# A decoder layer on eight cores: from interleaved tiles to a mixer phase and a feed-forward phase, both matrix products of the feed-forward by seven block products

## The chip, the cores and the metric

The kernel runs on the eight cores of one Trainium2 chip. Each core has its own share of the work, 8192 tokens of 1024 channels (four sequences), with no exchange between cores. Each core has TensorE (PE, matrix products), VectorE (DVE), ScalarE (ACT), GpSimd (POOL) and the DMA queues, here fed by SyncE (SP) and by POOL. The metric is the device time of the slowest core in microseconds (us). The kernel before takes 2357.64 us, the median of two runs (2353.17 and 2362.11).

## The reference

```python
proj = x @ w_in                                  # 1024 -> 1536 columns
xp, zg = proj[..., :512], gelu(proj[..., 512:])  # group A | group B (u, v)
pooled[g] = trailing_mean(xp[g], w) - xp[g]      # w = 2, 4, 8, 16 for the 4 groups
pool_out  = (pooled[g] @ pool_w[g]) * pool_scale
sgu_out   = u * (tril(W_s) @ layer_norm(v) + b)  # chunks of 128 positions, 4 heads
h = layer_norm(alpha * x + concat(pool_out, sgu_out) @ w_out)
y = layer_norm(alpha * h + (silu(h @ w_gate) * (h @ w_up)) @ w_down)   # 1024 -> 2 x 2816 -> 1024
```

The feed-forward part (the last line) is some four fifths of the matrix work. Inputs and outputs are float32; products are done in bfloat16.

## The kernel before

A tile is 512 tokens, four blocks of 128 rows; there are 16 tiles. The kernel walks over them, and each tile has a gate stage (`h @ w_gate`, `h @ w_up`, silu and product into `sb_aT`) and a down stage. The mixer of the next tile is woven into these two stages, as are the second layer norm of the tile before and the loads of x. A Python list, `ORDER`, fixes the order of all steps; each engine's program walks over the same list and issues its own part of each step, so the place of a step in the list is its place in every engine's queue.

Two forms of the products exist. The plain form takes 16 matmuls of 512 columns for each of 22 gate chunks, and 176 matmuls of 512 columns in the down stage. The block form splits each operand in halves and needs seven block products in the place of eight, with copies and sums on other engines between them: PE adds a product into a region of PSUM, ACT copies that region to another one (steps `c1` and `c2`), PE goes on adding there. Tiles 0 to 3 have a plain gate stage, tiles 4 to 15 the block form, in matmuls of 256 columns (line 860; `G_ORDER` is the order of the products, eleven batches of seven). The down stage is plain in tiles 0, 1, 2 and 15 (lines 876, 923, 936) and in block form in the others (line 912).

The weights are float32 in memory. During tiles 0 and 1 they are loaded with a cast by POOL's queue and written back as bfloat16; their block sums are made in tiles 2 and 3 by VectorE (lines 1303 to 1306 and 1316 to 1319). From then on the ring of seven buffers (`sb_ring`) is filled by SP with bfloat16 chunks.

Of the steps that matter below: `oc` and `on` are the two passes of VectorE over a block of 1024 channels in the first layer norm (lines 1072 and 1076), `hb` is ScalarE's bfloat16 copy of the result (line 1002), `t` turns it on PE (line 726), `u1`, `u0`, `a0` are VectorE's three steps of a batch (lines 1278, 1283, 1287), `s0` and `sg` ScalarE's two silus (line 1040), `a1` POOL's product (line 1402). In `batch_fill` the steps `oc`, `on` and `hb` of one block stand in three successive batches. The last tile ends with a sequence of its own (`end`), which leaves one block's norm behind the last matmul.

Of the kernel before, what the change touches and what calls it, by code (L numbers as in the profile page):

```python
# [28 lines left out]
NG = len(DN_GROUPS)
KH = NJ // 2  # L30
LAST = NMT - 1
W_TILES = range(3, LAST)

G_TILES = range(4, NMT)
NB = NJ // 2

W_ORDER = ([(1, g) for g in range(3)] + [(5, g) for g in range(3)] + [(2, 0), (2, 1)] + [(6, g) for g in range(3)] +
           [(2, 2)] + [(7, g) for g in range(3)] + [(3, g) for g in range(3)] + [(4, g) for g in range(3)])

G_PLACE = {5: 0, 7: 1, 6: 2, 4: 3}  # L40
T_PLACE = {5: 0, 4: 1, 7: 2, 6: 3}
OUT_K = (3, 2, 1, 0, 4, 5, 6, 7)


def product_order():

    seq = [(1, 0), (5, 0), (2, 0)]
    for n in range(NB):
        more = n + 1 < NB
        seq += [(6, n)] + [(1, n + 1), (5, n + 1)] * more + [(7, n), (3, n)] + [(2, n + 1)] * more + [(4, n)]  # L50
    return seq


G_ORDER = product_order()
G_AT = {pn: x for x, pn in enumerate(G_ORDER)}
NX = len(G_ORDER)

W_EARLY = ((6, NB - 2), (6, NB - 1), (3, NB - 1))


def tile_chunks(mt):

    down = [("w", i, g) for i, g in W_ORDER] if mt in W_TILES else [("d", h, g) for h in range(2) for g in range(NG)]
    if mt not in G_TILES:
        return [("g", j, 0) for j in range(NJ)] + down
    pairs = [("q", c, 0) for c in range((NX + 1) // 2)]
    if mt in W_TILES:
        return pairs[:-5] + [down[0]] + pairs[-5:-2] + [down[1], pairs[-2], down[2], pairs[-1]] + down[3:]
    return pairs + down


CHUNKS = [tile_chunks(mt) for mt in range(NMT)]
LOADS = [(mt, chunk) for mt in range(NMT) for chunk in CHUNKS[mt]]
# [3 lines left out]
def cast_load(k):  # L77
    mt, chunk = LOADS[k]
    return mt == 0 or (mt == 1 and CHUNKS[1].index(chunk) % 3 != 1)


CASTS = [cast_load(k) for k in range(LOAD[2, ("g", 0, 0)])]


def is_cast(k):
    return k < len(CASTS) and CASTS[k]


# [1505 lines left out]
```

## Time and profile before

| what | value |
|---|---|
| median of 2 runs | 2357.64 us |
| the profiled execution | 2353.53 us |
| its span, slowest core | 2351.7 us (core 5) |
| PE busy | 2285.8 us, 97% |
| VectorE busy | 1563.6 us, 66% |
| ScalarE busy | 870.1 us, 37% |
| DMA | 567.08 MB, mean 241 GB/s |

A span is the time from the first to the last instruction of a core. "Busy" is a share of it. In tables that group instructions, "mean ns" is the length of one instruction; for matmuls in a row this is longer than the distance from one to the next, because each begins while the one before it drains. That distance is read where many stand in one row: length of the row over their number.

### The profile page before, as it was taken

The numbers are of one execution on the slowest core, as the hardware profiler recorded it, in microseconds if no ns is written. First come the engines' busy times: TensorE is split into PE (matmuls) and PEld (weight loads), VectorE is DVE, ScalarE is ACT, GpSimd is POOL, SyncE is SP. The second block draws the span as 40 slices with busy tenths as digits, with TensorE's granted clock in tenths as the row PEclk, the third lists the DMA queues.
The fourth block names the chain that finished last, engine by engine and source line by source line (L and its number), as shares of the span: only waits on it lengthen the run. The fifth ranks groups of instructions, "written<-read, shape, count | busy, mean of one in ns | idle before, by whom it ended". The sixth has DMA issues, their size and how long they took to land.

```text
span 2351.7 us, 48385 instructions; the slowest of 8 cores (2337.0 to 2351.7 us)
## 1 busy us (share of the span) xinstructions
PE 2285.8 (97%) x14767; PEld 1406.1 (60%) x14767; DVE 1563.6 (66%) x2464; ACT 870.1 (37%) x1297; POOL 444.9 (19%) x507
## 2 busy tenths in 40 slices
PE   7899999999999999999999999999999999999997
PEld 3444444444457567575766757576675766657684
DVE  4753446657876676777676776776777677677654
ACT  3222222122135354353534435453443545335340
POOL 4111111001002113122121312113121221312111
PEclk9999999999999999999999999999999999999999
DMA  9899896966989889797988979889797988969893
GB/s 185 143 173 209 188 233 183 292 218 169 296 244 265 241 245 289 222 272 228 270 265 239 281 222 279 246 253 287 218 289 219 286 255 246 281 218 291 263 318 126
DMA packets 297955, 567.08 MB, mean 241 GB/s; under 512 B 26448, under 2 KB 150480, under 8 KB 297328
## 3 DMA queue, kind: packets, MB, share of 16 engines
q1 hardware_dynamic: 278816, 510.75, 69.7%
q0 software_dynamic: 18752, 52.71, 15.0%
q8 instruction: 135, 2.21, 0.4%
q14 instruction: 108, 0.88, 0.1%
q10 hardware_dynamic: 144, 0.52, 0.1%
HBM read 545.69 MB, written 68.16 MB: 261 GB/s over the span
## 4 chain that ended last, share of the span: by engine, by line
PE 80%; DMA 12%; DVE 3%; issue 2%; SPq 2%; POOL 0%; ACT 0%; DVEq 0%; ACTq 0%; POOLq 0%
PE ps L860 29%; PE ps L912 17%; PE ps L712 13%; PE ps L835 6%; PE ps L876 5%; DMA sb_ring<-scr_gu 5%; PE ps L812 3%; PE ps L819 2%; SPq L1444 1%; DMA sb_gt<-scr_dn 1%; PE ps L726 1%; DMA sb_ring<-wpT 1%; DMA sb_xp<-scr_dn 1%; DMA sb_ring<-scr_g 1%; DMA sb_ring<-w_gate_up 1%
## 5 line engine op out<-in xcount | busy, mean ns | idle before, releaser
L860 PE MATMUL ps<-sb_hT,sb_ring 128*128 128x256 bf16 x4224 | 528.8, 273 | 8.2 <-DMA sb_ring<-scr_gu 4.4
L860 PEld LDWEIGHTS ps<-sb_hT,sb_ring 128*128 128x128 bf16 x4224 | 408.7, 98 | 95.7 <-issue 21.2
L860 PE MATMUL ps<-sb_hS,sb_ring 128*128 128x256 bf16 x3168 | 410.5, 273 | 12.0 <-DMA sb_ring<-scr_gu 6.1
L1374 POOL TENSOR_TENSOR sb_lnst<-sb_lnst,sb_mhalf 128x1 f32<-128x1 f32 x192 | 151.3, 788 | 1194.2 <-DVE sb_lnst L1068 1173.2
L860 PEld LDWEIGHTS ps<-sb_hS,sb_ring 128*128 128x128 bf16 x3168 | 308.6, 98 | 52.3 <-issue 16.7
L835 PE MATMUL ps<-sb_hT,sb_ring 128*128 128x512 bf16 x1408 | 315.3, 383 | 11.8 <-DVE sb_aT L1208 6.4
L1402 POOL TENSOR_TENSOR sb_aT<-sb_silr,sb_pAB 128x512 bf16<-128x512 f32 x132 | 209.1, 1584 | 537.2 <-ACT sb_silr L1040 537.2
L912 PE MATMUL ps<-sb_ring,sb_aT 128*128 128x512 bf16 x1320 | 304.7, 380 | 2.5 <-DMA sb_ring<-scr_dn 2.3
L1040 ACT ACTIVATE sb_silr<-ps 128x512 f32<-128x512 f32 x264 | 149.4, 596 | 283.2 <-PE ps L860 261.2
L835 PEld LDWEIGHTS ps<-sb_hT,sb_ring 128*128 128x128 bf16 x1408 | 137.9, 99 | 183.6 <-issue 24.4
L1080 DVE SCALAR_TENSOR_TENSOR sb_hr<-sb_hr,ps 128x512 f32<-128x512 f32 x305 | 193.9, 680 | 73.2 <-DMA sb_hr<-x 19.6
L912 PEld LDWEIGHTS ps<-sb_ring,sb_aT 128*128 128x128 bf16 x1320 | 128.6, 98 | 149.4 <-issue 3.9
L1278 DVE TENSOR_TENSOR sb_pAB<-ps,sb_e 128x512 f32<-128x512 f32 x72 | 49.8, 692 | 168.5 <-PE ps L860 164.6
L1019 ACT ACTIVATE ps<-ps 128x512 f32<-128x512 f32 x132 | 77.1, 584 | 211.3 <-PE ps L860 210.6
L812 PE MATMUL ps<-sb_wout,sb_mixT 128*128 128x512 bf16 x608 | 141.0, 379 | 0.0
L1015 ACT ACTIVATE sb_silr<-ps 128x512 f32<-128x512 f32 x88 | 52.5, 597 | 235.1 <-PE ps L835 223.5
L876 PE MATMUL ps<-sb_ring,sb_aT 128*128 128x512 bf16 x588 | 132.6, 379 | 0.8 <-DVE sb_aT L1208 0.8
L1278 DVE TENSOR_TENSOR sb_pAB<-ps,sb_pAB 128x512 f32<-128x512 f32 x60 | 41.5, 692 | 127.3 <-PE ps L860 82.7
L912 PE MATMUL ps<-sb_ring,sb_gt 128*128 128x512 bf16 x528 | 125.2, 379 | 0.0
L712 PE MATMUL ps<-sb_xT,sb_wp 128*128 128x512 bf16 x480 | 112.9, 379 | 0.1
L712 PE MATMUL ps<-sb_xT,sb_wu 128*128 128x512 bf16 x480 | 112.9, 379 | 0.0
L712 PE MATMUL ps<-sb_wv,sb_xT 128*128 128x512 bf16 x464 | 109.4, 379 | 0.0
(154 smaller groups left out, 2692.6 us busy)
## 6 DMA issues: line engine op xcount, KB each, us to landing
sb_ring<-scr_g SPq DMA_DIRECT2D x528, 256.0 KB, 6.2
sb_ring<-scr_gu SPq DMA_DIRECT2D x396, 256.0 KB, 6.2
sb_ring<-scr_t SPq DMA_DIRECT2D x96, 512.0 KB, 5.1
sb_ring<-scr_dn SPq DMA_DIRECT2D x92, 512.0 KB, 5.3
out<-sb_hr SPq DMA_DIRECT2D x62, 512.0 KB, 7.5
sb_hr<-x SPq DMA_DIRECT2D x61, 512.0 KB, 12.0
sb_ring<-scr_gu SPq DMA_DIRECT2D x51, 512.0 KB, 10.3
sb_ring<-w_gate_up POOLq DMA_DIRECT2D x37, 512.0 KB, 12.7
```

Source lines behind the costliest of these rows:

```text
L712: ins = t.matmul(bank, lhsT=lhs(k), rhs=rhs(k), start=(k == 0), stop=(k == 7))
L812: ins = t.matmul(ps[:, bank, :], lhsT=mixT[:, k, i * 128:(i + 1) * 128], rhs=wout[:, k, n * 512:(n + 1) * 512], start=(k == 0), stop=(k == 7))
L835: ins = t.matmul(ps[:, BANKS[step][n], :], lhsT=ring[:, k % RING, c:c + 128], rhs=hT[:, kk, :], start=(kk == 0), stop=(kk == 7))
L860: ins = t.matmul(ps[:, BANKS[region, mt, n][0], 256 * j:256 * j + 256], lhsT=ring[:, k % RING, c:c + 128], rhs=rhs[:, kk, :], start=(p in ...
L876: ins = t.matmul(ps[:, at[b], :], lhsT=aT[:, k, b * 128:(b + 1) * 128], rhs=ring[:, s, 512 * (k - k0):512 * (k - k0) + 512], start=(k == 0 ...
L912: ins = t.matmul(ps[:, BANKS[region, mt, 0][q], :], lhsT=lhs, rhs=ring[:, s, 512 * kk:512 * kk + 512], start=(new and kk == 0), stop=(last ...
L1019: a.activation(out=ps[:, BANKS["U0", mt, i][0], :], in_=ps[:, BANKS["G0", mt, i][0], :], func=AF.Copy).then_inc(act["c1"], 1)
L1040: a.activation(out=silr[:, n, :], in_=ps[:, BANKS[region, mt, i][0], :], func=AF.Silu).then_inc(act[kind], 1)
L1080: return v.scalar_tensor_tensor(out=z, in0=z, scalar=factor, in1=src, op0=ALU.mult, op1=ALU.add)
L1278: v.tensor_tensor(out=u1t, in0=ps[:, BANKS["G1", mt, i][0], :], in1=e_of[i % 2], op=ALU.add).then_inc(dve["u1"], 1)
L1374: g.tensor_tensor(out=lnst[:, row, 15:16], in0=lnst[:, row, 14:15], in1=mhalf[:], op=ALU.pow).then_inc(pool["rs"], 1)
L1402: g.tensor_tensor(out=aT[:, 2 * i:2 * i + 2, 256:512], in0=silr[:, 1, :].rearrange("p (j t) -> p j t", j=2), in1=u1t.rearrange("p (j t) -> ...
```

## The change

The work is done in two phases. In the mixer phase the 16 tiles go through the mixer alone, one cycle each; the sum `alpha * x + mixer` of each block is stored to a scratch tensor in memory (`z_rows`, step `zo`). In the feed-forward phase the tokens are taken in 8 supertiles of 1024, both the gate and the down stage always in block form. The 33 weight chunks are loaded with a cast, summed and stored, three in each of the mixer cycles 0 to 10 (steps `cl`, `cm`, `cs`). The first layer norm of a block is done when its row comes back from memory (`zl`, then `zm` for its moments, then `oc`, `on`, `hb`): for supertile 0 in the mixer cycles 8 to 15, for supertile s+1 in the gate stage of supertile s. The ring has four buffers of 7 KB per partition.

The new orders, from the diff:

```diff
+X_ROWS = 8
+RING = 4
+CONVS = NJ + KH
+CONVS_MIX = CONVS
+PREP_TILE = 7
+
+SLOTS = ((1, 0), (7, 1), (3, 1), (2, 0), (6, 0), (4, 1), (5, 0))
...
+def mixer_cycle(m):
+
+    n, order = m + 1, []
+    blk = m - PREP_TILE
+    convs = mix_convs(m)
+    if n < NT:
+        order += [("x", n, b) for b in range(4)]
...
+    for b in range(4):
+        order.append(("o", m, b))
+        if n < NT and b < 2:
+            order += [("vn", n, 2 * b), ("vn", n, 2 * b + 1)]
+        order += [("oz", m, b), ("zo", m, b)]
+        if b % 2 and b // 2 < len(convs):
+            order += [("cm", convs[b // 2], 0), ("cs", convs[b // 2], 0)]
...
+    order += [("cl", c, 0) for c in convs[2:]]
+    if blk > 0:
+        order += [("oc", blk - 1, 0), ("on", blk - 1, 0), ("hb", blk - 1, 0)]
+    order += pooled_branch(n)
+    order += [step for c in convs[2:] for step in (("cm", c, 0), ("cs", c, 0))]
...
+def gate_tasks(st):
+
+    tasks = []
+    if st:
+        for b in range(8):
+            tasks.append([("lc", st - 1, b), ("ln2", st - 1, b), ("st", st - 1, b)])
+    after = []
+    if st + 1 < NS:
+        for b in range(8):
+            blk = 8 * st + 8 + b
+            after += [[("zm", blk, 0)], [("oc", blk, 0), ("on", blk, 0), ("hb", blk, 0)]]
+    if st:
+        head = [t for pair in zip(after[:4], tasks[4:]) for t in pair] if after else tasks[4:]
+        tasks = tasks[:4] + head + after[4:]
...
+    by = [[] for _ in range(NJ + 1)]
+    for i, task in enumerate(tasks):
+        by[1 + i * (NJ - 1) // max(len(tasks), 1)] += task
+    return by
+
+
+def gate_stage(st):
+    order, tasks = [], gate_tasks(st)
+    loads = [("zl", 8 * st + 8 + b, 0) for b in range(8)] if st + 1 < NS else []
+    for n in range(NJ + 1):
+        for p, lag in SLOTS:
+            if not 0 <= n - lag < NJ:
+                continue
+            order.append((f"g{p}", st, n - lag))
+            if p == 3:
+                order += tasks[n]
+                if loads and n >= 2 and n % 2 == 0:
+                    order.append(loads.pop(0))
+        order.append(("ring", LOAD[st, "q", n] + RING, 0))
+    return order
```

A gate slot n is thus the seven products g1(n), g7(n-1), g3(n-1), g2(n), g6(n), g4(n-1), g5(n), each of four matmuls of 512 columns. As before, g2(n) and g6(n) wait for ScalarE's copy `c1` of g1's region, g7(n) and g3(n) for its copy `c2` of g6's region, g4(n) for VectorE's `u1`. In the engine programs:

```diff
+                elif kind == "g7":
+                    t.wait_ge(act["c2"], nj(m, i))
...
+                elif kind == "g6":
+                    a.wait_ge(pe["g6"], nj(m, i))
+                    wait_bank(a, ("G1", m, i), 0)
+                    copy_bank(("G1", m, i), ("U0", m, i), 0).then_inc(act["c2"], 1)
...
                 elif kind == "hb":
-                    a.wait_ge(dve["on"], nth("on", mt, i))
...
+                    a.wait_ge(dve["on"], nth("on", m))
...
+                        for p in range(1, 8):
+                            d0, d1 = DOWN.index((p, 0)), DOWN.index((p, 1))
+                            s.dma_start(out=scr_w[d0:d1 + 1:d1 - d0, :, m - NJ, :].rearrange("c p d -> p c d"),
```

The down stage of a supertile is 14 products of 44 matmuls of 256 columns. Behind the last of them stand, for the last supertile, the moments of four blocks and the two passes of the second layer norm over five.

ScalarE's queue before, in a block-form gate stage where the copies `hb` (line 1002) stand; line 1019 is `c1`, 1024 `c2`, 1032 the copy `ee` of the E region, 1040 the silus:

```order
L1040 ACTIVATE sb_silr<-ps 128x512 x2
L1024 ACTIVATE ps<-ps 128x512
L1019 ACTIVATE ps<-ps 128x512
L1032 ACTIVATE sb_e<-ps 128x512
L1040 ACTIVATE sb_silr<-ps 128x512 x2
L1002 ACTIVATE sb_vh<-sb_hr 128x1024
L1024 ACTIVATE ps<-ps 128x512
L1019 ACTIVATE ps<-ps 128x512
```

ScalarE's queue now, in a gate slot with such a copy (line 675); line 631 is `c1` ahead of it and `c2` behind it, 698 and 703 are the silus, 693 is `ee`:

```order
L631 ACTIVATE ps<-ps 128x512
L675 ACTIVATE sb_hb<-sb_hr 128x1024
L698 ACTIVATE sb_silr<-ps 128x512
L631 ACTIVATE ps<-ps 128x512
L703 ACTIVATE sb_silr<-ps 128x512
L693 ACTIVATE sb_eS<-ps 128x512
L631 ACTIVATE ps<-ps 128x512
```

In both, the copy `hb` stands ahead of a `c2`. VectorE's queue in the same slot now (888, 893, 896 are `u1`, `u0`, `a0`; 734 and 738 are `oc` and `on`), the next slots with them:

```order
L888 TENSOR_TENSOR sb_u1t<-ps,sb_eS 128x512
L893 TENSOR_TENSOR ps<-ps,sb_eS 128x512
L896 TENSOR_TENSOR sb_aT<-sb_silr,ps 128x512
L734 SCALAR_TENSOR_TENSOR sb_hr<-sb_hr,sb_lnst,sb_g1B 128x1024
L738 SCALAR_TENSOR_TENSOR sb_hr<-sb_hr,sb_lnst,sb_b1B 128x1024
L888 TENSOR_TENSOR sb_u1t<-ps,sb_eS 128x512
L893 TENSOR_TENSOR ps<-ps,sb_eS 128x512
L896 TENSOR_TENSOR sb_aT<-sb_silr,ps 128x512
L726 BN_STATS sb_lnst<-sb_hr 128x6 x2
```

Now both passes of the norm stand in the same slot as the copy that reads their result, behind the slot's `u0` and `a0`.

## Rows read from the trace of the kernel before

**Rows 1.** The page: the span and the engines' busy time.

```profile
span 2351.7 us, 48385 instructions; the slowest of 8 cores (2337.0 to 2351.7 us)
PE 2285.8 (97%) x14767; PEld 1406.1 (60%) x14767; DVE 1563.6 (66%) x2464; ACT 870.1 (37%) x1297; POOL 444.9 (19%) x507
```

**Rows 2.** The chain of waits: start, length, what; matmuls in one piece.

```profile
37.76 17.43 PE ps L712 x80
...
55.19 6.91 PE ps L800 x32
...
688.08 9.50 PE ps L912 x44
...
709.60 6.11 PE ps L860 x56
```

**Rows 3.** The timeline of a batch: start, length, instruction, idle before and releaser.

```profile
1165.84 1.28 DVE L1072 SCALAR_TENSOR_TENSOR sb_hr<-sb_hr,sb_lnst,sb_g2B 128x1024 f32<-128x1024 f32 x1
...
1167.29 1.28 DVE L1076 SCALAR_TENSOR_TENSOR sb_hr<-sb_hr,sb_lnst,sb_b2B 128x1024 f32<-128x1024 f32 x1 [0.17 <-DVE sb_hr L1072]
...
1169.64 1.04 PE L860 MATMUL ps<-sb_hT,sb_ring 128*128 128x256 bf16 x8
...
1169.95 0.60 ACT L1032 ACTIVATE sb_e<-ps 128x512 f32<-128x512 f32 x1 [0.29 <-PE ps L860]
...
1170.51 1.04 PE L860 MATMUL ps<-sb_hS,sb_ring 128*128 128x256 bf16 x8
1170.92 0.69 DVE L1278 TENSOR_TENSOR sb_pAB<-ps,sb_pAB 128x512 f32<-128x512 f32 x1 [2.35 <-PE ps L860]
...
1171.66 0.70 DVE L1283 TENSOR_TENSOR ps<-ps,sb_pAB 128x512 f32<-128x512 f32 x1
...
1172.53 0.69 DVE L1287 TENSOR_TENSOR sb_aT<-sb_silr,ps 128x512 bf16<-128x512 f32 x1 [0.17 <-DVE ps L1283]
```

**Rows 4.** Groups of instructions by line and shape: count, busy us, mean ns, idle before.

```profile
L1076 DVE SCALAR_TENSOR_TENSOR sb_hr<-sb_hr,sb_lnst,sb_b1B 128x1024 f32<-128x1024 f32 x64 | 82.1, 1283 | 4.7 <-DVE sb_hr L1072 3.7
...
L1072 DVE SCALAR_TENSOR_TENSOR sb_hr<-sb_hr,sb_lnst,sb_g1B 128x1024 f32<-128x1024 f32 x64 | 82.1, 1283 | 1.4
...
L1165 DVE TENSOR_TENSOR sb_pAB<-sb_pAB 128x512 f32<-128x512 f32 x48 | 33.2, 692 | 8.2 <-DVE sb_pAB L1165 8.1
...
L1319 DVE TENSOR_TENSOR sb_xp<-sb_ring,sb_xp 128x512 bf16<-128x512 bf16 x9 | 3.8, 426 | 0.9
...
L1002 ACT ACTIVATE sb_vh<-sb_hr 128x1024 bf16<-128x1024 f32 x32 | 33.6, 1051 | 23.9 <-DVE sb_hr L1076 23.6
```

**Rows 5.** The timeline near 2297 us: PE waits for a copy `c2`.

```profile
2296.30 0.58 ACT L1024 ACTIVATE ps<-ps 128x512 f32<-128x512 f32 x1
...
2297.13 1.03 PE L860 MATMUL ps<-sb_hT,sb_ring 128*128 128x256 bf16 x8 [1.15 <-ACT ps L1024]
```

**Rows 6.** Timelines of PE, cores 5, 6, 3 and 6: matmuls behind an idle stretch.

```profile
783.72 2.92 PE L912 MATMUL ps<-sb_ring,sb_aT 128*128 128x512 bf16 x8 [2.34 <-DMA sb_ring<-scr_dn]
...
272.50 7.07 PE L835 MATMUL ps<-sb_hT,sb_ring 128*128 128x512 bf16 x31 [2.25 <-DMA sb_ring<-w_gate_up]
...
272.77 9.92 PE L835 MATMUL ps<-sb_hT,sb_ring 128*128 128x512 bf16 x32 [3.10 <-DMA sb_ring<-w_gate_up]
...
1610.38 3.01 PE L912 MATMUL ps<-sb_ring,sb_aT 128*128 128x512 bf16 x7 [2.73 <-DMA sb_ring<-scr_dn]
```

**Rows 7.** Busy time by window, core 5: PE, PEld, DVE, ACT, POOL, granted clock, DMA share, GB/s.

```profile
784.00:786.00 2.00, 2.00 (x7) 0.68 (x6) 2.00 (x2) 0.00 (x0) 2.00 (x2) 0.60 0.86 300
```

**Rows 8.** DMA queues in 200 to 300 us, then 1400 to 1700 us: packets, MB, share.

```profile
q0 software_dynamic: 2649, 8.30, 56.7%
q1 hardware_dynamic: 3372, 12.27, 34.7%
...
q1 hardware_dynamic: 43377, 74.73, 80.0%
```

**Rows 9.** The timeline of the last 35 us.

```profile
2319.11 19.21 PE L936 MATMUL ps<-sb_ring,sb_aT 128*128 128x512 bf16 x110
...
2341.93 2.08 DVE L1338 SCALAR_TENSOR_TENSOR sb_hr<-sb_hr,sb_lnst,sb_b2B 128x512 f32<-128x512 f32 x3 [0.17 <-DVE sb_hr L1072]
```

More of the change, by code:

```diff
@@ L41 @@
-T_PLACE = {5: 0, 4: 1, 7: 2, 6: 3}
-OUT_K = (3, 2, 1, 0, 4, 5, 6, 7)
[L45 to L69, printed above, removed]
@@ new lines, in down_stage, with norm @@
+def down_stage(st):
+    order = [("s1", st, 0), ("s1", st, 1), ("s3", st, 0)]
+    turn = {9: (0, 1), 10: (2, 3), 11: (4, 5), 12: (6, 7)}
+    def norm(b):
+        return [("lc", st, b), ("ln2", st, b), ("st", st, b)]
+    for i, (p, c) in enumerate(DOWN):
+        order.append((f"d{p}", st, c))
+        order.append(("ring", LOAD[st, "d", i] + RING, 0))
+        if (p, c) == (3, 1):
+            order.append(("ys", st, 0))
+        if (p, c) == (4, 1):
+            order.append(("ys", st, 1))
+        if st + 1 < NS:
+            order += [("t", 8 * st + 8 + b, 0) for b in turn.get(i, ())]
+            if (p, c) == (4, 0):
+                order += [("hs", st + 1, i) for i in range(4)]
+        else:
+            order += [step for b in {11: (0, 1), 12: (2,), 13: (3, 4, 5, 6, 7)}.get(i, ()) for step in norm(b)]
+    return order
@@ L284 @@
+def make_order():
+    order = opening()
+    for m in range(NT):
+        order += mixer_cycle(m)
+    order.append(("gain2", 0, 0))
+    for st in range(NS):
+        order += gate_stage(st) + down_stage(st)
+    return [s for s in order if s[0] != "ring" or s[1] < len(LOADS)]
 ORDER = make_order()
@@ L296, with nth @@
 NTH = number_steps()
[L299 to L332 removed]
+def nth(kind, a, b=0):
+    return NTH[kind, a, b]
 def psum_plan():
     banks, before, holder = {}, {}, {}
[L338 removed]
+    turn = 0
     def take(step, at):
@@ L344, in take, with next_banks @@
             holder[b] = (step, n)
-    def next_banks(phase, n):
-        pool = {"open": (0, 1, 2, 3, 4, 5, 6, 7), "gate": (5, 6, 4, 7), "batch": (6, 7), "plain": (6, 5), "down": (2, 4),
-                "last": (2,)}[phase]
-        at = tuple(pool[(turn[phase] + j) % len(pool)] for j in range(n))
-        turn[phase] += n
-        return at
-    def stretch(mt):
-        return "batch" if mt in G_TILES else "gate"
-    phase = "open"
+    def next_banks(n):
+        nonlocal turn
+        at = tuple((turn + j) % 8 for j in range(n))
+        turn += n
+        return at
@@ L393, in psum_plan @@
     return banks, before
 BANKS, BEFORE = psum_plan()
-PLAIN_HALVES = [(mt, h) for mt in range(NMT) if mt not in W_TILES for h in range(2)][:-1]
 def last_sums():
@@ L411, with conv_out_totals @@
 PW_LAST = last_sums()
+def conv_out_totals():
+    at, total = [], [0, 0]
+    for c in range(CONVS):
+        total[c % 2] += 16 * (2 if c < NJ else 7)
+        at.append(total[c % 2])
+    return at
+CONV_OUT = conv_out_totals()
 def build_nc():
@@ L1519, in build_nc @@
+            for r in range(16):
+                s.wait_ge(x_out[r], 16 * (NBLK // 16))
         with nc.Block() as block:
```

1584 lines of the change are left out of this document (571 added, 1013 removed), and 3 rows, old and new, of the table behind.

## The prediction

> **What bounds the kernel now.** The page comes first: TensorE is busy for 97% of the span and the next engine for 66% [rows 1], so the time is TensorE's issue time plus what it waits. The chain of waits gives that issue time, because it shows matmuls in a row: 17.43 us for 80 of 512 columns is 0.218 us each, 9.50 for 44 is 0.216, and 6.11 for 56 of 256 columns is 0.109 [rows 2]. A matmul of 512 columns thus costs what two of 256 do; the mean lengths in the grouped table would tell another story (a longer matmul looks cheaper by the column), and are not used. Then the timeline of one batch shows the relay between engines [rows 3], and the DMA table what the queues can carry [rows 8]. The change is costed against the profiled execution, 2353.5 us with a span of 2351.7, that is 4 us below the median of two runs.
>
> **TensorE's work.** Before, the gate stages are 1408 matmuls of 512 columns and 7392 of 256, or 304 + 806 = 1110 us; the down stages are 2552 of 512, 551 us. Now both are block products throughout: 8 x 616 of 512 columns (8 x 133.1 = 1065 us) and 8 x 616 of 256 (8 x 67.1 = 537 us). The gain is 1661 - 1602 = **59 us**, and the mixer's matmuls are the same ones. A supertile with its 64 small turns takes about 204 us, the eight together 1630.
>
> **What the gate slots add.** The waits come from the order, not from the amount of work. A product is 4 x 0.216 = 0.863 us. Between the end of g3(n-1) and the start of g7(n) TensorE has five products, 4.3 us. In a slot with a norm, the following has to be done in that time, one behind the other, since ScalarE's `hb` waits for VectorE's `on`, and `c2(n)` stands behind `hb`. From the issue end of g3(n-1): VectorE starts after 0.41 (1170.92 against 1170.51), ScalarE would after 0.31 (1169.95 against 1169.64); `u0` 0.70, a gap of 0.17, `a0` 0.69 [rows 3]; `oc` 1.28, a gap of 0.17, `on` 1.28 [rows 3, 4]. That is 4.6 us, of which overlap of the ends gives back 0.1. No row has VectorE releasing `hb` alone, so 0.1 to 0.3 us is taken for it, as for the other releases; then `hb` 1.05 [rows 4], the silu and `c2`, 0.5 and 0.6, and 0.25 until TensorE starts (2296.88 to 2297.13) [rows 5]. The sum is 7.0 us. **TensorE waits 2.7 us** in each such slot. Rows 5 are this very wait, for `c2`, in the one place where the old order has it, 1.15 us long. Elsewhere before, `hb` stands ahead of a `c2` as well, but its `on` is a batch older, so it costs 1.05 us and nothing more.
>
> There are 7 x 8 = 56 such slots (supertiles 0 to 6). The moments of a block (two passes, about 2.1 us with their small steps) share a slot with a norm in six of them, which makes 5.0 us there; in six the norm is in slot 21, where only four products follow, one 0.9 us more. Sum: 56 x 2.7 + 6 x 2.3 + 6 x 0.9 = **171 us**. In slots without a norm the same count ends 1 us before TensorE needs `c2` or `u1`, also with the second norm's two passes, so these cost nothing.
>
> **The clock.** Waits of this length touch it. Behind 2.34 us of idle time the granted clock was 0.60 of 2.4 GHz in the window [rows 7], and eight matmuls took 2.92 us where 1.89 is usual; behind 2.73 us seven took 3.01, behind 3.10 us 32 took 9.92 where 7.07 is usual, but behind 2.25 us 31 took the usual 7.07 [rows 6]. Over the four, the fall to 1.2 GHz costs 1.7, 1.8, 2.9 and 0 us (the first two counted to the end of the slow stretch), and I take 1.45 as the mean, as waits of 2 to 3 us on the other cores show both outcomes: 57 x 1.45 = **82 us**, with 0 and 130 as the bounds. The Trainium skill, "TensorE: Matmul & The Clock Gate", "Why this matters for your kernels", asks only that TensorE not idle for more than about 3 us between bursts. By that rule most of these waits would leave the clock alone; the row at 2.34 us speaks against it, the one at 2.25 us for it.
>
> **Other costs of the feed-forward phase.** At each change of supertile `c1` follows g1 at once (0.9 us), VectorE comes out of the down stage with four blocks' moments (5 us) and is late for the first `u1`: about 4 us x 7. In supertile 0 the first two moments stand in slots 1 and 3 but their rows are only issued for in slots 2 and 4, behind ring loads: 10 us. Together 38 us. The ring itself moves 0.92 MB per 6 us slot, some 170 GB/s with rows and stores, against 330 GB/s and more that the queue reaches [rows 8]; it costs nothing, and if it did the waits would name `sb_ring`.
>
> **The mixer phase.** The output projection of tile 0 begins at 55.2 us now [rows 2]; with the spatial steps ahead of it I take 58. A cycle is 160 matmuls of 512 columns and 16 small ones, 35.8 us on TensorE. VectorE has in a cycle with three chunks 38 operations of up to 0.69 us, 12 of 0.43 for the chunks [rows 4] and small ones, with gaps about 36 us; from cycle 8 also a block's norm, 41 to 43. DMA is the tightest: POOL's casts of 2.62 MB (xT and three chunks) at 8.30 MB per 56.7 us are 17.9 us, and 6.95 MB of plain traffic (x, z, seven stored pieces for four loaded) at 12.27 MB per 34.7 us are 19.7, together 37.6 us [rows 8]; at the 95% that such stretches reach, 39.7. The eleven down chunks are stored in pieces of 512 bytes per partition, which no row shows; between the price by the byte (2.6 us a chunk) and the price by the packet in a stretch with many narrow ones (43377 in 240 us of 16 engines, 88 ns each, so 9.9 us a chunk) I take 5.6, nearer the first, because that price includes packets of 2 KB and more. Cycle 7 comes to 48 us, 8 to 10 to 51 each, 11 to 14 to 37.5. Sum: 58 + 7 x 39.7 + 48 + 152 + 150 + 13.8 for the last projection = **699 us**, 86 above what TensorE alone would need, bounds 640 and 750. The queues hold chunk loads, x and z together, so late chunks hold VectorE at `cm` and, behind it, the projections' banks.
>
> **The end.** Now 9 us of norm lie behind the last matmul, at 2338, and 10 more of stores [rows 9]. After the change four blocks' moments (5 us), five norms (5 x 2.75) and a store lie there, 24 us.
>
> **Sum.** 699 + 1630 + 171 + 82 + 38 + 24 = 2644 us of span, 2 more around it: **2646 us**, 12% slower. The 59 us saved, and the 66 us of waits there are now, are small against 171 + 82 + 86.
>
> **Rivals.** (a) The clock holds through the waits, as the skill's rule has it: 2646 - 82 = 2564 us. For it speaks the row behind 2.25 us, against it the other three. (b) Every wait costs clock, and the narrow stores cost the packet price: 48 us and 11 x 4.3 = 47 us more, 2741. (c) The norms' chain is covered after all (`hb` earlier in ScalarE's queue than I read, or VectorE ahead): 2646 - 171 - 82 = 2393, within 2% of now. The order speaks against it, as `hb` stands ahead of `c2` and waits for `on` of the same slot. (d) The other side: TensorE bounds both phases. It decides if each relay to `c2` ends within 4.3 us and the mixer's transfers within 35.8 us; then (c) less 86 gives 2307 us, 2.1% faster. Against it: 7.0 and 39.7.
>
> **Chances.** The forecast has 0.53, (a) 0.22, (b) 0.13, (c) 0.07, (d) 0.05. The range of 80% reaches from (a) with a quick mixer phase, 2505, to near (b), 2735; left out are (c), (d) and the far ends. A measurement here tells about 2% from no change. Faster by over 2%: 0.04; within 2%: 0.07; slower: 0.89.
>
> **What would show it.** In the timeline of a gate stage, PE idle 2.4 to 2.8 us before a g7 with ScalarE's copy (line 631) as releaser, 56 times, and line 675 idle before on VectorE's line 738; granted clock under 1 behind many of these. By window, mixer cycles of 40 us to cycle 6, near 50 in 8 to 10, DMA share over 0.9; the phase's end near 700 us. A supertile of about 240 us, the last near 207. The prediction is wrong if PE's waits name something else (`sb_ring`, `sb_aT`), if supertiles 1 to 6 last as long as the last, or if the mixer phase ends near 615.

## The result and the profile after

The change makes the kernel **slower by 15.6%**: the ratio to the kernel before is 1.1555, 95% interval 1.1531 to 1.1579. The kernel before took 2353.2 us in the median of its runs beside it. The profiled execution of the changed kernel took 2722.56 us; disturbed executions, of which this kernel had many (the median over all eleven is 2835 us), are left out of the ratio and of all that follows. The forecast was 2646 us within 2505 to 2735.

The page of the changed kernel; the first two lines answer to [rows 1], the last two are its groups for the gate products and for the copy `hb`:

```profile
span 2720.6 us, 44555 instructions; the slowest of 8 cores (2688.2 to 2720.6 us)
...
PE 2343.7 (86%) x13249; PEld 1281.0 (47%) x13249; DVE 1614.6 (59%) x2463; ACT 765.2 (28%) x1323; POOL 452.0 (17%) x516
...
L481 PE MATMUL ps<-sb_hT,sb_ring 128*128 128x512 bf16 x2816 | 750.7, 397 | 217.9 <-ACT ps L631 181.8
...
L675 ACT ACTIVATE sb_hb<-sb_hr 128x1024 bf16<-128x1024 f32 x64 | 67.6, 1056 | 541.7 <-DVE sb_hr L738 541.7
```

TensorE was busy for 97% of the span before and is for 86% now: 377 us of idle time instead of 66. Its busy time rose as well, by 58 us, although the change takes matmuls away. The list of PE's waits says where most of the idle time lies (total us, times, longest; core 1, the slowest):

```profile
PE ps L481 <- ACT ps L631: 181.8, 64, 4.8
PE ps L574 <- DVE sb_mixT L813: 52.6, 15, 9.2
PE ps L481 <- DVE sb_u1t L888: 35.5, 22, 9.1
PE ps L459 <- DVE sb_t L803: 27.2, 10, 10.3
PE ps L459 <- ACT sb_xp L659: 21.2, 3, 9.2
```

The first line holds the wait of the forecast: g7 waits for `c2` (line 631) 56 times, 174 us in all. The other 8 waits of the line, of 0.98 us each, are g2 waiting for `c1` at the start of a supertile; both copies have this line. Its working is seen in the timeline of one such slot, which stands beside [rows 3, 5] (start, length, instruction, idle before and releaser):

```profile
1072.25 0.69 DVE L896 TENSOR_TENSOR sb_aT<-sb_silr,ps 128x512 bf16<-128x512 f32 x1 [0.17 <-DVE ps L893]
...
1072.85 1.28 DVE L734 SCALAR_TENSOR_TENSOR sb_hr<-sb_hr,sb_lnst,sb_g1B 128x1024 f32<-128x1024 f32 x1
...
1074.31 1.28 DVE L738 SCALAR_TENSOR_TENSOR sb_hr<-sb_hr,sb_lnst,sb_b1B 128x1024 f32<-128x1024 f32 x1 [0.17 <-DVE sb_hr L734]
1075.74 1.06 ACT L675 ACTIVATE sb_hb<-sb_hr 128x1024 bf16<-128x1024 f32 x1 [7.55 <-DVE sb_hr L738]
1076.70 0.58 ACT L698 ACTIVATE sb_silr<-ps 128x512 f32<-128x512 f32 x1
1077.18 0.59 ACT L631 ACTIVATE ps<-ps 128x512 f32<-128x512 f32 x1
...
1078.16 1.87 PE L481 MATMUL ps<-sb_hT,sb_ring 128*128 128x512 bf16 x4 [3.68 <-ACT ps L631]
```

ScalarE sits in front of `hb` for 7.55 us, with a silu and `c2` queued behind it, until VectorE has done both passes of the norm. TensorE then waits 3.68 us, and the next four matmuls take 1.87 us where 1.03 is usual.

The mixer phase, by window (length; PE, PEld, DVE, ACT, POOL busy; granted clock, DMA share, GB/s); the two rows are cycles 0 and 1, and cycles 2 and 3:

```profile
66.00:147.00 81.00, 75.04 (x352) 33.97 (x351) 58.87 (x112) 16.30 (x32) 12.58 (x20) 0.94 0.88 194
147.00:243.00 96.00, 77.86 (x352) 34.39 (x352) 60.87 (x116) 15.16 (x28) 16.72 (x34) 0.90 0.89 200
```

The first gate product starts at 748.40 us. The eight supertiles last 259, 245, five times 247 to 248, and 203 us; the last matmul ends at 2693.2 and the kernel at 2720.6. The last row of PE in the timeline:

```profile
2679.76 13.48 PE L497 MATMUL ps<-sb_ring,sb_aT 128*128 128x256 bf16 x122
```

Between the first gate product and the last matmul the eight cores need 1940 to 1945 us each. They differ in the mixer phase: the first gate product starts at 719.3 us on the fastest core and at 748.4 on the slowest, 734.0 in the mean.

### The profile page after: what moved, and what is told of

Its sections match the earlier page's. It is cut to its first block, busy times and chain, and to the rows that moved or that the text cites. A ratio compares the mean times of both kernels' runs of the same rounds, so it can differ in the third digit from the quotient of the medians.

```text
span 2720.6 us, 44555 instructions; the slowest of 8 cores (2688.2 to 2720.6 us)
## 1 busy us (share of the span) xinstructions
PE 2343.7 (86%) x13249; PEld 1281.0 (47%) x13249; DVE 1614.6 (59%) x2463; ACT 765.2 (28%) x1323; POOL 452.0 (17%) x516
## 3 DMA queue, kind: packets, MB, share of 16 engines
q8 instruction: 126, 2.06, 0.3%
## 4 chain that ended last, share of the span: by engine, by line
PE 41%; DVE 26%; issue 14%; DMA 8%; POOL 5%; ACT 4%; DVEq 1%; SPq 1%; ACTq 0%; POOLq 0%
PE ps L497 19%; PE ps L481 17%; DMA sb_conv_mix<-w_ff 4%; POOL sb_aT L994 4%; DVE sb_pAB L828 4%; DVE sb_hr L734 4%; DVE sb_lnst L726 3%; PE ps L574 3%; DVE ps L893 3%; DVE sb_hr L738 3%; DMA scr_g<-sb_conv_mix 2%; DVE sb_t L803 2%; DVE sb_u1t L888 2%; ACT ps L631 1%; PE ps L459 1%
## 5 line engine op out<-in xcount | busy, mean ns | idle before, releaser
L481 PE MATMUL ps<-sb_hT,sb_ring 128*128 128x512 bf16 x2816 | 750.7, 397 | 217.9 <-ACT ps L631 181.8
L481 PE MATMUL ps<-sb_hS,sb_ring 128*128 128x512 bf16 x2112 | 580.7, 401 | 0.0
L481 PEld LDWEIGHTS ps<-sb_hT,sb_ring 128*128 128x128 bf16 x2816 | 277.2, 101 | 604.0 <-issue 323.5
L497 PE MATMUL ps<-sb_ring,sb_aT 128*128 128x256 bf16 x3520 | 395.5, 273 | 0.0
L994 POOL TENSOR_TENSOR sb_aT<-sb_silr,sb_u1t 128x512 bf16<-128x512 f32 x176 | 264.8, 1504 | 761.0 <-ACT sb_silr L703 760.8
L497 PEld LDWEIGHTS ps<-sb_ring,sb_aT 128*128 128x128 bf16 x3520 | 343.5, 98 | 41.6 <-issue 1.1
L631 ACT ACTIVATE ps<-ps 128x512 f32<-128x512 f32 x416 | 242.5, 590 | 349.9 <-PE ps L497 278.7
L726 DVE BATCH_NORM_STATS2 sb_lnst<-sb_hr 128x6 f32<-128x512 f32 x256 | 165.4, 683 | 24.0 <-DMA sb_hr<-z_rows 20.7
L497 PE MATMUL ps<-sb_ring,sb_sS 128*128 128x256 bf16 x1408 | 158.9, 273 | 0.6 <-DVE sb_sS L901 0.6
L497 PEld LDWEIGHTS ps<-sb_ring,sb_sS 128*128 128x128 bf16 x1408 | 137.3, 98 | 18.0 <-issue 2.3
```

Of the source, the lines that this page charges most:

```text
L481: ins = t.matmul(bank, lhsT=ring[:, k % RING, c:c + 128], rhs=rhs[:, kk, :], start=(new and kk == 0), stop=(kk == 3), skip_group_check=True)
L497: ins = t.matmul(bank, lhsT=lhs[:, kk, 128 * q:128 * q + 128], rhs=ring[:, k % RING, 256 * kk:256 * kk + 256], start=(new and q % 2 == 0 a ...
L631: return a.activation(out=ps[:, BANKS[to][n], :], in_=ps[:, BANKS[frm][n], :], func=AF.Copy)
L726: return v.bn_stats(out=lnst[:, row, 6 * c:6 * c + 6], in_=src)
L994: g.tensor_tensor(out=aT[:, i, 512:1024], in0=silr[:, 1, :], in1=u1t[:], op=ALU.mult).then_inc(pool["a1"], 1)
```

## The experiments

Cycle lengths in the mixer phase, from one first output projection to the next, and the start of the first gate product (us), taken from the timelines of PE on the slowest core of each run. The experiments on the mixer phase refer to this table.

```
                 cycle 0    1    2    3    4    5    6    7    8    9   10   11   12   13   14 | first gate
changed             37.8 43.5 43.4 53.0 41.4 43.1 42.4 55.8 47.7 52.4 50.2 39.0 40.0 38.4 38.3 | 748.4
e3_pool_order       38.0 44.3 43.9 44.3 49.5 44.2 43.3 43.1 53.5 51.5 49.9 39.0 40.0 40.0 38.4 | 746.0
e2_wide_stores      37.7 42.4 43.5 52.9 43.8 44.6 43.3 56.9 51.3 49.4 50.0 40.7 40.0 38.3 40.0 | 758.4
e5_three_buffers    38.1 41.8 42.1 43.0 43.7 42.6 42.3 42.7 47.1 47.3 47.1 39.0 40.0 38.3 40.0 | 717.9
e6_no_passes        38.1 37.7 40.6 52.6 41.3 40.6 39.5 54.4 44.9 45.5 45.1 38.7 38.4 40.0 38.7 | 719.1
e8_spread           37.6 42.6 36.8 44.1 37.1 45.2 37.1 35.9 40.4 40.0 41.8 40.4 41.7 40.4 41.6 | 685.3
```

The slowest core alone can mislead here, as the cores of one run lie 7 to 35 us apart at the end of this phase. The same from all eight cores (means; cycles 0 to 2 and 4 to 6 are the ordinary ones, without the norm and without a new sequence's memsets); e1, e1b and e7 leave the mixer phase as it is:

```
                 first gate: mean, earliest, latest | an ordinary cycle | cycle 3 | cycle 7 | 8 to 10 together
changed                      734.0   719.3   748.4  |       41.1        |  51.3   |  53.0   |  143.7
e1_hb_next_slot              739.4   719.8   750.7  |       41.6        |  52.0   |  53.4   |  144.1
e1b_hb_slot_end              744.0   726.4   754.5  |       41.7        |  52.8   |  54.1   |  146.0
e7_early_rows                730.9   718.5   743.6  |       41.1        |  52.0   |  51.7   |  142.0
e3_pool_order                732.1   715.2   746.0  |       42.7        |  43.0   |  42.8   |  149.1
e2_wide_stores               737.7   725.1   758.4  |       42.0        |  52.5   |  53.1   |  140.3
e5_three_buffers             706.3   693.3   717.9  |       40.6        |  41.9   |  42.6   |  138.6
e6_no_passes                 722.0   704.1   738.6  |       40.5        |  50.3   |  53.6   |  136.2
e8_spread                    681.0   677.8   685.3  |       38.8        |  43.8   |  36.0   |  122.2
```

The four kernels with the same mixer phase (changed, e1, e1b, e7) have means from 731 to 744 us, 737 together, so a run within some 7 us of 737 shows nothing. The ordinary cycle of e3 is long because its cycle 4 takes 48.2 us.

### e1_hb_next_slot: the copy `hb` one slot later

```diff
-            after += [[("zm", blk, 0)], [("oc", blk, 0), ("on", blk, 0), ("hb", blk, 0)]]
+            after += [[("zm", blk, 0)], [("oc", blk, 0), ("on", blk, 0)]]
...
-        by[1 + i * (NJ - 1) // max(len(tasks), 1)] += task
+        at = 1 + i * (NJ - 1) // max(len(tasks), 1)
+        by[at] += task
+        if task[0][0] == "oc":
+            by[at + 1].insert(0, ("hb", task[0][1], 0))
```

> ScalarE's copy hb of the gate stages is moved one slot later, behind g3 and its VectorE steps of the next slot, so that the norm's second pass is a slot old when it comes; nothing else changes, all work stays. If the order of the queues causes the waits (my theory), the 56 waits of PE for the copy c2 of 2.5 to 4.8 us go, and the clock falls behind them with them: supertiles 0 to 6 shrink from about 247 us to about 212, the run by 7 x 35 = 245 us from 2722 to about 2475, and the mixer phase still ends at about 748 us. If the amount of work on VectorE and ScalarE is what costs (rival: the waits only move to u1, a1 or the silus), less than 100 us comes back and PE's idle time names VectorE's u1 or ScalarE again.

Measured 2491.21 us, ratio to before 1.0546 (1.0516 to 1.0575): 231 us less than the changed kernel, by one place in a list. PE's waits, and a window from the first down product of one supertile to that of the next; behind them the same window in the changed kernel:

```profile
PE ps L484 <- DVE sb_u1t L891: 51.1, 33, 7.9
...
PE ps L484 <- ACT ps L634: 10.9, 14, 1.1
...
1120.73:1334.61 213.88, 207.19 (x1297) 123.70 (x1296) 142.89 (x198) 79.04 (x134) 49.13 (x38) 0.99 0.54 182
```

```profile
1181.52:1429.26 247.74, 218.57 (x1297) 126.02 (x1296) 143.09 (x198) 78.90 (x134) 42.60 (x38) 0.94 0.48 157
```

The waits for ScalarE's copies fell from 181.8 to 10.9 us, of which 8 are the eight starts of a supertile. With the same 1297 matmuls, PE's busy time fell from 218.6 to 207.2 us and the granted clock rose from 0.94 to 0.99. So a supertile loses 11 us to the clock on top of its waits. The sum: 171 us of waits and 7 x 11 of clock, less 16 us more of waits for `u1`, is 232. These 16 us are what the run is above the 2475 expected.

### e1b_hb_slot_end: the copy `hb` in the same slot, behind ScalarE's other work

```diff
-            after += [[("zm", blk, 0)], [("oc", blk, 0), ("on", blk, 0), ("hb", blk, 0)]]
+            after += [[("zm", blk, 0)], [("oc", blk, 0), ("on", blk, 0)]]
...
+        order += [("hb", t[1], 0) for t in tasks[n] if t[0] == "on"]
```

(The added line stands in `gate_stage`, behind a slot's seven products.)

> The copy hb stays in its slot but stands behind ee at the slot's end instead of ahead of the silu and c2. By the order theory hb then begins about 4.8 us and ends 5.9 us behind the end of g3, and c1 of the next slot, needed by g2 at 6.0 us, is 0.6 to 0.8 us late: 56 short waits of PE before g2, about 40 us, too short for the clock to fall: about 2515 us. If any wait of PE in these slots cost clock as well, PE's busy time in a supertile would stay near 218 us and the run near 2570. If work and not order is what costs, it stays above 2620.

Measured 2526.86 us, supertiles of 218 us. The waits for ScalarE's copies, and the window of one supertile:

```profile
PE ps L482 <- ACT ps L632: 42.0, 56, 2.9
...
1131.88:1349.83 217.95, 207.85 (x1298) 123.51 (x1297) 143.56 (x198) 81.38 (x134) 48.46 (x38) 0.99 0.54 179
```

Eight of the 56 waits are those at the start of a supertile. The other 48 are no longer g7's for `c2`: they stand before g2, for the copy `c1` that now comes behind `hb`, as expected, and are 0.71 us long in the mean, 34 us in all. The clock stays at 0.99. It is the place of `hb` ahead of `c2` that made the wait, not its work.

### e3_pool_order: the third chunk's load behind GpSimd's memsets

```diff
-    order += [("cl", c, 0) for c in convs[2:]]
...
-    order += pooled_branch(n)
+    branch = pooled_branch(n)
+    cut = branch.index(("p", n, 0)) + 1 if n % 4 else branch.index(("pw", n, 0)) + 1
+    order += branch[:cut] + [("cl", c, 0) for c in convs[2:]] + branch[cut:]
```

The reason for this run is in the changed kernel's timeline of cycle 3:

```profile
223.39 1.25 POOL L959 DMA_DIRECT2D sb_conv_mix<-w_ff  x2 [22.37 <-DMA scr_g<-sb_conv_mix]
224.62 0.20 POOL L1003 MEMSET sb_xp<- 128x16 f32 x2
224.94 0.71 DVE L828 TENSOR_TENSOR sb_pAB<-sb_xp 128x526 f32<-128x526 f32 x1 [8.87 <-POOL sb_xp L1003]
...
233.70 1.87 PE L459 MATMUL ps<-sb_wv,sb_xT 128*128 128x512 bf16 x4 [9.23 <-DVE sb_t L803]
```

POOL waits 22.37 us until the buffer it wants to load again has been stored. The small memset queued behind it, which only every fourth tile needs, comes late; VectorE waits 8.87 us for it and TensorE 9.23 us for VectorE.

> The mixer cycle's third chunk load on POOL's queue is moved behind the pooled branch's p steps (in every fourth tile behind its fix steps), so that POOL's memset and fix for a new sequence no longer stand behind its wait for a stored chunk. If that queue order causes the longer cycles 3 and 7 (53 and 56 us against 42 and 48 beside them), these two lose 8 to 11 us each and the run 15 to 22 us: about 2703. The rival says that DMA sets these cycles anyway: the cycles keep their sum and the run stays within 5 us of 2722.

Measured 2716.45 us. Cycles 3 and 7 fell to 44.3 and 43.1 us, as the wait in the queue would have it, but cycles 4 and 8 rose by 8.1 and 5.8, and the phase ends 2.4 us earlier only (1.9 in the mean of the cores, within their spread). The rival of the expectation holds. A reading that fits, and that no run shows by itself: while TensorE waited in the long cycles, the chunks caught up with it.

### e2_wide_stores: the down chunks stored in wide pieces

```diff
-                        for p in range(1, 8):
-                            d0, d1 = DOWN.index((p, 0)), DOWN.index((p, 1))
...
+                        s.dma_start(out=wide[m - NJ, :, 0:2048].rearrange("p (u c) -> p u c", u=4),
+                                    in_=c[:, 0:4, :]).then_inc(conv_out[m % 2], 16)
+                        s.dma_start(out=wide[m - NJ, :, 2048:3584].rearrange("p (u c) -> p u c", u=3),
+                                    in_=c[:, 4:7, :]).then_inc(conv_out[m % 2], 16)
```

(The same bytes land in another arrangement, so the down weights are not those of the reference.)

> The 11 down chunks are stored as the gate chunks are, in two transfers of 4 and 3 KB per partition in the place of seven with 512-byte pieces, so the down weights land permuted. If the narrow pieces cost DMA time (my price was 3 us a chunk), cycles 7 to 10 (56, 48, 52, 50 us) fall to 42 to 45 each, but for the 10 us of cycle 7 that POOL's order adds: 25 to 35 us less, about 2692. If VectorE's norm (5 us more per cycle) makes these cycles long, they keep 45 us and more and the run loses under 10 us.

Measured 2729.39 us. Cycles 7 to 10, in which the down chunks are stored, last 207.6 us together against 206.1 with the narrow pieces; in the mean of the cores it is 193.4 against 196.7. Neither is near the 25 to 35 us that costly pieces would have given back. SyncE's queue from 426 to 576 us, here and then in the changed kernel (packets, MB, share of 16 engines):

```profile
q1 hardware_dynamic: 6480, 22.42, 45.6%
```

```profile
q1 hardware_dynamic: 21024, 22.42, 49.7%
```

14,544 packets more took 4.1% of 150 us on 16 engines, 6.8 ns each. The wide run spends 25 ns of an engine on 512 bytes of this queue, so a narrow piece costs about a quarter more than its bytes, some 0.6 us a chunk where the forecast had 3. It is an estimate, from one run each.

### e5_three_buffers: a third buffer for the chunks

```diff
+        conv3 = at("conv3", 24576, [128, 8, 512], BF16)
...
-            return conv_mix[:, c % 2]
+            return conv_mix[:, c % 3] if c % 3 < 2 else conv3[:]
...
-                    if m >= 2:
-                        g.wait_ge(conv_out[m % 2], CONV_OUT[m - 2])
+                    if m >= 3:
+                        g.wait_ge(conv_out[m % 3], CONV_OUT[m - 3])
```

> A third buffer for chunks under conversion (it lies where normalised rows 6 and 7 land, which are free until cycle 13), so a chunk's load waits for the store of the chunk three before it instead of two before. Theory A, the relay of the two buffers (load, passes, store, load) lengthens cycles 0 to 11: VectorE's 71 us of waits for w_ff ahead of the first pass of a chunk and GpSimd's 318 us of waits at the chunk loads all but go, cycles 3 and 7 fall from 53 and 56 us to about 43, and the first gate product starts at about 700 us instead of 748; in all about 2675 us. Theory B, those cycles are full of transfers (mean DMA share 0.90 from 66 to 615 us, 1.00 in the two cycles from 243 to 328): the waits move from the chunks to the rows of x and xT, cycles 0 to 11 keep at least nine tenths of their 549 us, and the first gate product starts at 725 to 745 us; in all about 2710 us.

Measured 2688.75 us, the first gate product at 717.9, 30 us earlier (28 in the mean of the cores). That lies between the two expectations. Cycles 3 and 7 lost 10 and 13 us, and cycles 8 to 10 nine together (5 in the mean); the ordinary cycles keep their length, 40.6 us for 41.1 in the mean, and VectorE still waits for chunks. Its wait, and a window that holds the greater part of cycle 4, cycle 5 and the start of cycle 6:

```profile
DVE sb_conv_mix L844 <- DMA sb_conv_mix<-w_ff: 55.8, 10, 6.8
...
243.00:328.00 85.00, 74.77 (x348) 33.19 (x347) 59.51 (x114) 15.92 (x32) 13.68 (x22) 0.94 0.98 220
```

The wait for one of two buffers (A) was worth some 30 us, three quarters of it in cycles 3 and 7. The ordinary cycles do not hang on it, as B had it; the DMA share is 0.98 here.

### e8_spread: two chunks per cycle instead of three

```diff
-    return [c for c in (3 * m, 3 * m + 1, 3 * m + 2) if c < CONVS_MIX]
+    first = 2 * m + min((m + 1) // 2, 3)
+    end = 2 * (m + 1) + min((m + 2) // 2, 3)
+    return list(range(first, min(end, CONVS_MIX)))
```

> The same two buffers, but the 33 chunks are spread over cycles 0 to 14 of the mixer (three in cycles 0, 2 and 4, two in each other) instead of three in each of the cycles 0 to 10. Theory B, the transfers of three chunks with a tile's own fill the cycle: with two chunks a cycle moves about 8.4 MB instead of 9.8, the cycles with two fall to 39 to 41 us, those at the end rise from 38.4 to 40, and the first gate product starts at about 700 us; in all about 2675 us. Theory A, the relay of two buffers: it too has one chunk fewer per cycle, so it gives the same here and differs in the run with three buffers. A third view, that it is VectorE's passes (1.69 us each chunk) that lengthen a cycle, keeps the sum over the cycles and gives 740 to 748 us.

Measured 2659.86 us, 63 us less than the changed kernel. The first gate product:

```profile
685.29 1.03 PE L483 MATMUL ps<-sb_hT,sb_ring 128*128 128x512 bf16 x4
```

At 685.3 it comes 63 us earlier (53 in the mean of the cores), better than with the third buffer and than the 700 expected, and the cores are only 7.5 us apart. Cycles 1, 3 and 5, each behind one that converts three chunks, last 43 to 45 us, cycles 2, 4, 6 and 7 last 36 to 37, little above TensorE's own 35.8. From cycle 8 on, with a norm in each, it is 40 to 42. VectorE's waits for chunks are 26.0 us instead of 71.2. The window that holds half of cycle 6, cycle 7 and cycle 8:

```profile
328.00:426.00 98.00, 93.64 (x474) 43.82 (x473) 79.66 (x146) 24.26 (x44) 17.42 (x36) 1.00 1.00 247
```

PE is busy for 96% of it, at a clock of 1.00 and a DMA share of 1.00. A share of 1.00 is not one fixed rate, though: the changed kernel shows it too, in cycles 4 and 5, where only 226 GB/s are moved and PE is busy for 88%:

```profile
243.00:328.00 85.00, 75.00 (x353) 33.81 (x353) 61.03 (x119) 15.92 (x32) 13.77 (x22) 0.95 1.00 226
```

### e6_no_passes: VectorE's passes on the chunks left out

```diff
-                    after(v.tensor_tensor(out=s[:, 3, :], in0=s[:, 7, :], in1=s[:, 0, :], op=ALU.subtract))
...
+                    v.tensor_copy(out=s[:, 3, 0:8], in_=s[:, 7, 0:8]).then_inc(dve["cm"], 1)
```

> VectorE's four passes on each chunk are left out (a copy of 8 elements in their place, slots 2, 3, 4 and 6 of a chunk are zeros, so the feed-forward weights are not those of the reference); loads, stores and the two buffers stay. If VectorE's 56 us of passes lie on the path of the mixer, its end comes 40 to 56 us earlier, at 692 to 708 us. If the transfers or the relay bound it (A and B), the end comes 0 to 15 us earlier, at 733 to 748 us. The supertiles behind keep their times.

Measured 2719.85 us for the kernel. On its slowest core the last supertile, which the edit does not touch, took 233 us at a granted clock of 0.86 in place of 203, so only the mixer phase is read from the run. This core is not the slowest one in that phase, and its 719.1 us may not be compared with the 748.4 of the changed kernel. From all eight cores the first gate product starts at 722.0 us in the mean and at 738.6 at the latest, against 734.0 and 748.4: 10 to 12 us earlier, and 15 us below the 737 of the four kernels with this mixer phase. That is the 0 to 15 of the second view, the transfers or the buffers, and not the 40 to 56 of the first. Most of it, 7.5 us, lies in cycles 8 to 10, where VectorE has a norm to do as well. The ordinary cycles go from 41.1 to 40.5 us, and cycles 3 and 7 keep 50 and 54. So only about a quarter of the 56 us of passes lies on the path. VectorE was busy for 69% of the window from 66 to 615 us before this edit.

### e7_early_rows: the first supertile's rows loaded one per slot

```diff
-                if loads and n >= 2 and n % 2 == 0:
+                if loads and (st == 0 or n >= 2 and n % 2 == 0):
```

The reason is in the changed kernel's first gate stage: VectorE waits there for rows of `z_rows` that are asked for a slot after the step that reads them:

```profile
768.18 1.29 DVE L726 BATCH_NORM_STATS2 sb_lnst<-sb_hr 128x6 f32<-128x512 f32 x2 [10.38 <-DMA sb_hr<-z_rows]
...
792.95 1.29 DVE L726 BATCH_NORM_STATS2 sb_lnst<-sb_hr 128x6 f32<-128x512 f32 x2 [8.60 <-DMA sb_hr<-z_rows]
```

> In the first supertile alone the eight loads of the next supertile's rows are issued one in each of the slots 0 to 7 instead of one in every second slot from slot 2 on. VectorE's waits for them (10.4, 8.6 and 1.7 us at 768, 793 and 817 us) go, and the first supertile falls from 259 us to about 248, so 2712 us in all. Rival: the clock and the copies in the same slots take it back or the loads only collide with those of the ring; then the first supertile stays at 255 us or more.

Measured 2697.49 us. The first gate stage fell by 19.8 us, from 187.9 to 168.1 (first gate product to first down product), more than the 11 expected; a wait of 2.1 us for a row is left. The whole run is 25 us shorter, but 5 of them lie in the mixer phase, which the edit does not touch.

### e9_together: `hb` a slot later, chunks spread, rows early

> The three edits that each took time away, in one kernel: hb one slot later, the 33 chunks spread over cycles 0 to 14, and the first supertile's loads of rows one per slot. If they act on different stretches they add up: 2491 us of the first, less the 54 us by which the spread brought the first gate product forward, less 14 us of the first supertile (159 us from its first gate product to its first down product with hb later, where the seven others take 143), so about 2423 us and a ratio to before of 1.028. The three stretches do not add up if the rows' loads collide with the ring's or if the clock had already paid for the waits twice: then 2440 to 2460 us. A kernel faster than before (under 2357 us) would need more than the waits that are left, and neither view gives it.

Measured 2410.25 us, ratio 1.0267 (1.0245 to 1.0289); before took 2347.09 on that chip. The three edits add up: 231 + 63 + 20 is 314, and 312 us of the changed kernel's loss are taken back. (The expectation counted 54 us for the spread where it is 63, and so came out at 2423.) Its page and waits:

```profile
PE 2247.7 (93%) x13249; PEld 1260.8 (52%) x13249; DVE 1611.5 (67%) x2463; ACT 762.9 (32%) x1323; POOL 493.1 (20%) x516
...
PE ps L579 <- DVE sb_mixT L818: 42.2, 11, 11.0
PE ps L486 <- DVE sb_u1t L893: 40.3, 30, 5.6
PE ps L486 <- ACT ps L636: 10.8, 14, 1.1
...
65.00:694.00 629.00, 572.43 (x2787) 262.74 (x2788) 481.95 (x887) 135.04 (x251) 96.43 (x180) 0.97 0.90 214
```

PE is busy for 2247.7 us, 38 less than before [rows 1], out of the 59 that the block products save by count. It idles 160 us where the old kernel idles 66. Of that, 57 us lie in the window above (629 less 572), nearly all of it the mixer phase. No version that was run beats the kernel before.

## Why the forecast came out so

The direction and the main mechanism held; the time was 77 us too low (2646 against 2722.6), most of it in the mixer phase. The measured column is of the slowest core.

| term | forecast | measured | off |
|---|---|---|---|
| mixer phase to the first gate product | 699 | 748.4 | +49 |
| eight supertiles' bare work | 1630 | 1639 | +9 |
| waits for `c2` in slots with a norm | 171 | 174 | +3 |
| clock behind them | 82 | 91 | +9 |
| changes of supertile, supertile 0 | 38 | 41 | +3 |
| the end | 24 | 27.4 | +3 |

The bare work is 8 x 204.9, PE's busy time of the last supertile (201.25) and the 3.6 us of turns that it lacks. The clock term is what the PE busy time of supertiles 0 to 6 (214.9 to 219.8, 217.9 in the mean) has above that, 13.0 each. Of the 181.8 us of waits for ScalarE's copies, 8 x 0.98 are the first slot of each supertile, which the forecast counts with the changes of supertile. That term is the rest of the 1944.8 us from the first gate product to the last matmul.

**The wait for `c2`** is shown by e1 and e1b. There are 56 of them as forecast, and 8 of 0.98 us at the supertiles' starts. An ordinary one lasts 2.54 to 2.58 us where 2.7 was forecast, and up to 4.8 where a block's moments stand in the same slot (5.0 forecast). From supertile 1 on those in slot 21 last 3.4 to 3.8 (3.6 forecast). Others of 3.3 to 3.9 us the forecast did not have: there the slot before had passes of a norm too and VectorE came late already, as in the timeline above (POOL's product on line 994 takes 2.20 us there, 1.26 in most places). In the sum they make up for the places where it was too high. Rival (c), that the chain is covered, falls with this.

**The clock** fell as forecast in size, and e1 shows it apart from the waits: 11 of the 13 us of a supertile go when they go. A wait cost 1.6 us of clock in the mean (91 over 56) where 1.45 was taken. So rival (a) falls. Which wait loses the clock is not a matter of its length alone. Three waits with the two products behind each:

```profile
1055.21 1.02 PE L481 MATMUL ps<-sb_hT,sb_ring 128*128 128x512 bf16 x4 [3.31 <-ACT ps L631]
1056.08 1.03 PE L481 MATMUL ps<-sb_hS,sb_ring 128*128 128x512 bf16 x4
...
1161.57 1.02 PE L481 MATMUL ps<-sb_hT,sb_ring 128*128 128x512 bf16 x4 [2.57 <-ACT ps L631]
1162.43 1.50 PE L481 MATMUL ps<-sb_hS,sb_ring 128*128 128x512 bf16 x4
...
804.18 1.63 PE L481 MATMUL ps<-sb_hT,sb_ring 128*128 128x512 bf16 x4 [2.06 <-ACT ps L631]
805.60 1.91 PE L481 MATMUL ps<-sb_hS,sb_ring 128*128 128x512 bf16 x4
```

Four matmuls take 1.03 us at the full clock and 1.91 at the lower one. Behind 3.31 us the first eight matmuls kept the full clock; behind 2.57 and 2.06 us it fell. The Trainium skill, "TensorE: Matmul & The Clock Gate", "A second HAM failure mode: psum-queue depth-cycling", tells of a kernel with matmuls of 512 columns whose many short pauses between groups cost throughput although the median matmul looks unchanged. The trace agrees: PE's clock is 0.94 over a supertile with eight such pauses and 0.99 with them gone.

**The mixer phase** is the part of the forecast that failed, in these steps:
- The price of an ordinary cycle, 39.7 us, was the sum of the transfers at 95% of the queues. It was too small: 41.1 us in the mean of the cores, 41.9 on the slowest (+13 over the six). That the transfers set this cycle is borne out: the four kernels with this mixer phase have 41.1 to 41.7, a third buffer 40.6, VectorE's passes left out 40.5, and only fewer chunks a cycle shorten it clearly (38.8).
- It did not follow the chunk loads past every step of POOL's queue. A chunk's load waits there for the store of the chunk two before it, and in cycles 3 and 7 this wait stands ahead of the memset of every fourth tile: +13 and +8 us. e3 showed the place, and that curing it alone gives next to nothing back, as cycles 4 and 8 grow instead. With a third buffer (e5) the two cycles fall to 42 and 43 us and no other grows by more than 2.3. The forecast named late chunks but gave them no price.
- The narrow stores, priced between 2.6 and 9.9 us a chunk and taken at 5.6, cost little above their bytes (e2). Cycles 8 to 10 came to 150 us for 152 all the same, 144 in the mean of the cores; the means of e5 (139), e6 (136) and e8 (122) show that waits for buffers, VectorE's passes beside its norm, and the third chunk filled that room. Here the sum came out for a wrong reason. The Trainium skill, "DMA: Bandwidth & Descriptors", "Specifications", gives 512 bytes as the least size of a transfer at full rate. The trace agrees in the main, with 6.8 ns above 25 for such a piece.
- The opening took 65.9 us, not 58 (+8), cycles 11 to 14 were 1.4 us longer each (+6), and the last projection 2.
- All these are terms of one core, and the time is that of the slowest. It reaches the first gate product 14 us behind the mean of the eight (748.4 against 734.0), for which the forecast had no term. Why the cores differ here is open; with two chunks a cycle they are 7.5 us apart instead of 29.

**Supertile 0**: the late rows were forecast at 10 us in all; two waits alone are 10.4 and 8.6 us of VectorE, and e7 gives 20 back on TensorE. That is 10 more than forecast, and the term is only 3 above; so the 4 us for each change of supertile were too many, about 3 each.

**The other rivals.** The measured time lies near (b), 2741, but not by its mechanisms: not every wait loses the clock (91 us, not 130), and the narrow stores are nearly free; the excess came from the waits for buffers in cycles 3 and 7, a cycle of transfers priced too low, the opening, and the slowest core's distance from the others, none of which a rival held. (a) would need the clock to hold, and (d), a faster kernel, the relay to `c2` within TensorE's work and the mixer's transfers within 35.8 us a cycle. e9 has nearly the first of these and is still slower than before. Of its 160 us of idle time, 55 are in the mixer phase, 25 in the opening and 27 behind the last matmul, and the rest are waits for `u1` and ScalarE's copies. That the old order hid such stretches under another tile's products is argued from its 66 us of idle time, not tried by a run.

## What to carry to other kernels

A copy that waits for another engine must not stand ahead of a copy on which TensorE waits: look, for each instruction in a queue, at what it waits for and what is queued behind it, and move it to where its input is long done. One such place in a list was worth 231 us here. A stage with double buffers can be held up by a load that waits for a store, where TensorE is busy for 83% and VectorE for 69%, and a wait in one queue can hold small work of another kind behind it. Where the queues are nearly full as well, spreading the transfers over more of the time can beat a further buffer (63 us against 30). On several cores, compare a stage by the mean over all of them and not only by the core that ended last: for the run without VectorE's passes that core alone shows 29 us, the eight together 12. And before work is gathered in a phase of its own, ask what ran beside it before, and what its waits will cost with nothing to fill them.

## What the runs showed of the hardware

- Pauses of 2.5 to 4.8 us, eight in a supertile of 247 us, made the granted clock 0.94 instead of 0.99 and cost 11 us of matmul time each supertile; a single pause of 3.31 us did not lower it at once.
- Stores in pieces of 512 bytes cost 6.8 ns a packet above their bytes (25 ns), where the upper price of the forecast, from a stretch with mixed packets, had about ten times that.
- Eight cores with dense matmuls held a granted clock of 0.99 to 1.00 through whole supertiles (e1_hb_next_slot, e8_spread's mixer window), and the DMA engines 247 GB/s beside it at a share of 1.00; the same share went with 226 GB/s in the changed kernel.
- Eight cores with the same program and the same amount of work, in one execution, ended a phase with a DMA share of 0.90 up to 29 us apart (719 to 748 us), and the following phase, at a share of 0.4 to 0.5, added no more than 5 us to that.
